# Input projection of a decoder layer: natural row order of w_in and x, first squares on ScalarE, small matmuls at TensorE's start

## The chip, the cores and the metric

The kernel runs on one core of a Trainium2 chip. The metric is the device time of one execution in microseconds; below, "the profiled execution" is one that the hardware profiler recorded.

## What is computed

One decoder layer for 256 tokens of 1024 numbers in float32, followed by a final RMSNorm. The part that the change touches is the first norm and what is projected from it:

```python
def rms_norm(x, g):
    xf = x.astype(jnp.float32)
    y = xf * lax.rsqrt(jnp.mean(xf * xf, axis=-1, keepdims=True) + EPS)
    return (y * g.astype(jnp.float32)).astype(x.dtype)

h = rms_norm(x, norm_mix[l])
z = h @ w_in[l]            # 1024 x 4648: qa, ka, va, qb, ckv, iq, ik, iw, ga, gb
...
x = x + (ga * oa + gb * ob) @ w_out[l]
x = x + memory_cross_attention(rms_norm(x, norm_x[l]), rms_norm(mem, mem_norm[l]), ...)
x = x + hier_moe(rms_norm(x, norm_moe[l]), ...)   # 32 experts, three 2 MB matrices each
return rms_norm(x, final_norm)
```

## The kernel before

The kernel is written as one block with a program for each engine; the order on every engine is the order of the code, and semaphores tie the engines together. SyncE issues all transfers, in one row. Weights of the front part go through a ring of three slots of 2 MB (`fill`), those of the experts through eleven slots, each filled again when its matmuls are done (`chunk_used`).

Projections are done in split precision: ScalarE rounds the weights of a job to `w_high` (`split_weights`, L1026), VectorE forms the rest `w_low` (`low_weights`, L405), and the normed activations are split in the same way into `h_high` (ScalarE, L1016) and `h_low` (VectorE, L1256). Each job is then three products. The first is `iq` (L660): 16 matmuls of w_high with h_high, 16 of w_low with h_high, 16 of w_high with h_low. Then come `ikw`, `ckv` and the others in the order of the list `JOBS`.

At the start, x's two tiles of 128 tokens are loaded, then the identity matrix (`ident`), the gain `norm_mix`, the iq weights, the ikw weights and small tables. Tile 0 is squared and summed by ScalarE (L1005), tile 1 by VectorE (L1245). GpSimd makes the inverse root of each (L1578, L1580). ScalarE scales tile 0 (L1009), VectorE tile 1 (L1249). TensorE turns both tiles in 16 transposes of 128x128 (`turn`, L561), tile 0 first; `turn_done` counts a block pair only when both tiles of it are turned. It then makes the bias-table product (L647) and begins iq.

The contraction index d is laid over partitions as d = 8 p + k, so that a partition's eight rows of w_in are neighbours in memory. To match it, the scaling of x writes with a permutation: element q*8 + k goes to k*128 + q. ScalarE does the same again for the experts late in the kernel, whose weights are laid out in this way too.

The experts' stage follows the attention parts: eight steps of four experts with twelve 2 MB units each.

Of the kernel before, what the change touches and what calls it, by code (L numbers as in the profile page):

```python
# [8 lines left out]
ALU = mybir.AluOpType  # L9
ACT = mybir.ActivationFunctionType  # L10
# [5 lines left out]
P = 128  # L16
# [138 lines left out]
def decoder_layer(nc, x, mem, rel_bias, final_norm, norm_mix, w_in, ckv_norm, w_uk, w_uv, w_oa, w_ob,  # L155
                  w_out, norm_x, mem_norm, wq_x, wk_x, wv_x, wo_x, norm_moe, w_group, b_group,
                  w_router, b_router, w1, w3, w2, consts, buckets, below, out):
    with ExitStack() as ctx:
# [3 lines left out]
        def sem(name):  # L162
            return ctx.enter_context(nc.semaphore(name))
# [75 lines left out]
        below_sb = probT[0:2 * HEADS, 1, 1, :]  # L239
        iwT = memory_kv_data[0:IDX_HEADS, 0:T]  # L240
# [35 lines left out]
        gain0_in = sem("gain0_in")  # L276
# [136 lines left out]
        def _(sp):  # L413
            def cols(c0, n):
                return w_in2.rearrange("(p k) n -> p k n", k=KD)[:, :, c0:c0 + n]
# [24 lines left out]
            sp.dma_start(gain[:, 0, :], norm_mix[0].rearrange("(p k) -> p k", k=KD)).then_inc(gain0_in, 16)  # L440
# [113 lines left out]
        def _(pe):  # L554
# [89 lines left out]
            pe.wait_ge(ident_in, 16)  # L644
            turn(xn, xn_set)
# [357 lines left out]
        def _(act):  # L1003
# [7 lines left out]

            def split_turned(n, b, g, high):

                act.wait_ge(turn_done, 4 * n + b + 1)
                for k in range(2 * b, 2 * b + 2):
                    m = act.activation(high[:, k, :], turned[:, k, :], ACT.Copy, scale=gain[:, g, k:k + 1])  # L1016
                m.then_inc(h_high_set, 1)
# [21 lines left out]
            act.wait_ge(x_in[0], 16)  # L1039
            square(x_sb[:, 0, :], 0, 0, xn[:, 0, :], squares[0])  # L1040
            act.wait_ge(rstd_set[0], 1)
            scaled(x_sb[:, 0, :], 0, 0).then_inc(xn_set[0], 1)
            act.wait_ge(gain0_in, 16)
            split_weights(0)
            for b in range(4):
                split_turned(0, b, 0, h_high)
# [182 lines left out]
        def _(dve):  # L1229
# [18 lines left out]
            def scaled(src, n):  # L1248
                return dve.tensor_scalar(xn[:, 1, :].rearrange("p (k q) -> p k q", k=KD),  # L1249
                                         src.rearrange("p (q k) -> p k q", k=KD), rstd[:, n, 1:2], None, ALU.mult)  # L1250

# [16 lines left out]
            dve.wait_ge(x_in[1], 16)  # L1268
            square(x_sb[:, 1, :], 0, xn[:, 1, :])
            dve.wait_ge(rstd_set[1], 1)  # L1270
            scaled(x_sb[:, 1, :], 0).then_inc(xn_set[1], 1)
            dve.wait_ge(gain0_in, 16)
            low_weights(dve, SPLITS[0])
            for b in range(4):
                split_turned(0, b, 0, h_high, h_low)
# [349 lines left out]
```

## Time and profile before

| | us |
|---|---|
| median of 3 runs | 723.22 |
| lowest and highest of them | 719.39, 723.78 |
| profiled execution | 722.28 |
| its span | 720.5 |
| TensorE busy in it | 518.2 |
| VectorE busy | 203.6 |
| ScalarE busy | 145.0 |
| GpSimd busy | 16.8 |

The span is from the first to the last recorded instruction; the profiled execution's own time is 1.78 us longer. PE is TensorE (PEld its weight loads), DVE VectorE, ACT ScalarE, POOL GpSimd, SP SyncE, and SPq and so on their sequencers. L12 is line 12 of the kernel. In the timeline, several equal instructions in a row are merged, with their count behind an x and the time of all of them; the bracket has the idle time before and what ended it. "DMA share" is the busy share of the 16 DMA engines; values a little above 1 come from the edges of a window.

### The profile page before, as it was taken

How to read it: one execution, taken by the hardware profiler on the slowest of the kernel's cores; microseconds unless marked ns; L12 is line 12 of the kernel's file. 1: busy time of each engine (PE TensorE's matmuls, PEld its weight loads, DVE VectorE, ACT ScalarE, POOL GpSimd, SP SyncE). 2: the span in 40 equal slices, each digit the busy share in tenths (PEclk: the TensorE clock that was granted, in tenths of full speed). 3: DMA queues.
4: the chain of work that ended last, by engine and by line, in shares of the span. 5: the costliest groups of instructions: out<-in, count | busy, mean ns of one | idle time of the engine just before them, and what ended most of it. 6: DMA issues, size and time to landing. Idle time of an engine off the chain costs nothing.

```text
span 720.5 us, 8729 instructions
## 1 busy us (share of the span) xinstructions
PE 518.2 (72%) x3798; PEld 328.3 (46%) x3798; DVE 203.6 (28%) x369; ACT 145.0 (20%) x248; POOL 16.8 (2%) x28
## 2 busy tenths in 40 slices
PE   4889999999879799795574474584575448357484
PEld 3789998898779654241131141141123114113121
DVE  4678566276775523010010010010000001001002
ACT  6444456254433422100000000000000000000002
POOL 1200001001000100000000000000000000000001
PEclk9989999999999999898797796798779779679787
DMA  8897533633379597999999999999999999999991
GB/s 288 261 353 256 177 117 117 234 118 117 118 272 409 213 372 270 430 428 427 428 427 430 427 428 429 426 428 427 428 427 429 427 428 428 428 428 427 420 390 74
DMA packets 48217, 244.21 MB, mean 339 GB/s; under 512 B 9072, under 2 KB 18480, under 8 KB 37424
## 3 DMA queue, kind: packets, MB, share of 16 engines
q1 hardware_dynamic: 48176, 243.62, 83.7%
q8 instruction: 32, 0.52, 0.3%
q14 instruction: 9, 0.07, 0.0%
HBM read 242.53 MB, written 4.22 MB: 342 GB/s over the span
## 4 chain that ended last, share of the span: by engine, by line
PE 48%; DMA 42%; DVE 4%; ACT 3%; issue 1%; SPq 1%; POOL 0%; POOLq 0%; PEldq 0%; DVEq 0%; ACTq 0%
PE ps L626 15%; DMA slots_late<-in_w 12%; PE ps L899 10%; DMA slots_own<-in_w 8%; DMA attn_data<-in_w 8%; PE ps L640 6%; PE ps L904 5%; DMA slot_spare<-in_w 4%; DMA slot_last<-in_w 4%; DMA slot_mixed<-in_w 4%; PE ps L608 2%; PE ps L971 1%; PE ps L913 1%; PE ps L561 1%; PE ps L660 1%
## 5 line engine op out<-in xcount | busy, mean ns | idle before, releaser
L899 PE MATMUL ps<-slots_own,x_sb 128*32 128x512 f32 x256 | 97.8, 672 | 20.2 <-DMA attn_data<-in_w 12.4
L899 PE MATMUL ps<-slots_late,x_sb 128*32 128x512 f32 x336 | 81.6, 675 | 41.6 <-DMA slots_own<-in_w 15.9
L405 DVE TENSOR_TENSOR w_low<-slots_own,w_high 128x2048 fp32r<-128x2048 f32 (+1 forms) x33 | 68.0, 2061 | 53.8 <-ACT w_high L1026 53.8
L1536 DVE TENSOR_TENSOR bqT<-ps,bqT 128x512 f32<-128x512 f32 x8 | 5.5, 691 | 237.6 <-ACT bqT L1203 237.6
L899 PE MATMUL ps<-slot_last,x_sb 128*32 128x512 f32 x112 | 61.0, 707 | 10.7 <-DMA slot_spare<-in_w 10.7
L904 PE MATMUL ps<-slots_own,vb 128*32 128x512 f32 x160 | 55.6, 711 | 15.7 <-DMA attn_data<-in_w 7.9
L1200 ACT ACTIVATE vb<-ps 128x256 f32<-128x256 f32 x8 | 3.1, 383 | 311.0 <-PE ps L941 311.0
L626 PE MATMUL ps<-h_high,w_high 128*128 128x256 f32 x224 | 64.8, 289 | 0.0
L626 PE MATMUL ps<-h_low,w_high 128*128 128x256 f32 x224 | 63.7, 284 | 0.0
L626 PE MATMUL ps<-h_high,w_low 128*128 128x256 f32 x224 | 63.6, 284 | 0.0
L1026 ACT ACTIVATE w_high<-slots_own 128x2048 fp32r<-128x2048 f32 (+1 forms) x33 | 56.1, 1700 | 23.4 <-PE ps L640 14.9
L899 PEld LDWEIGHTS ps<-slots_late,x_sb 128*32 128x32 f32 x336 | 21.1, 122 | 79.7 <-issue 79.7
L904 PE MATMUL ps<-attn_data,vb 128*32 128x512 f32 x128 | 45.0, 723 | 16.6 <-DMA slots_late<-in_w 8.4
L899 PE MATMUL ps<-slot_mixed,x_sb 128*32 128x512 f32 x80 | 45.9, 739 | 10.9 <-DMA attn_data<-in_w 10.9
L899 PE MATMUL ps<-attn_data,x_sb 128*32 128x512 f32 x160 | 45.1, 668 | 3.2 <-DMA slots_late<-in_w 3.2
L899 PE MATMUL ps<-slot_spare,x_sb 128*32 128x512 f32 x80 | 38.6, 711 | 10.9 <-DMA slots_own<-in_w 10.9
L626 PEld LDWEIGHTS ps<-h_high,w_high 128*128 128x128 f32 x224 | 43.4, 194 | 1.1 <-issue 1.1
L626 PEld LDWEIGHTS ps<-h_low,w_high 128*128 128x128 f32 x224 | 43.4, 194 | 0.2 <-issue 0.2
L626 PEld LDWEIGHTS ps<-h_high,w_low 128*128 128x128 f32 x224 | 43.3, 193 | 0.0
L899 PEld LDWEIGHTS ps<-slots_own,x_sb 128*32 128x32 f32 x256 | 23.0, 122 | 39.2 <-issue 39.2
L904 PE MATMUL ps<-slot_spare,vb 128*32 128x512 f32 x64 | 35.5, 718 | 7.2 <-DMA slots_own<-in_w 7.2
L1542 DVE COPY x_sb<-ps 128x512 f32<-128x512 f32 x8 | 5.5, 691 | 117.0 <-PE ps L904 117.0
(245 smaller groups left out, 976.0 us busy)
## 6 DMA issues: line engine op xcount, KB each, us to landing
slots_late<-in_w SPq DMA_DIRECT2D x27, 2048.0 KB, 34.9
slots_own<-in_w SPq DMA_DIRECT2D x26, 2048.0 KB, 34.9
attn_data<-in_w SPq DMA_DIRECT2D x18, 2048.0 KB, 33.3
slot_spare<-in_w SPq DMA_DIRECT2D x9, 2048.0 KB, 34.8
slots_own<-in_w_in SPq DMA_DIRECT2D x8, 2048.0 KB, 9.0
slot_last<-in_w SPq DMA_DIRECT2D x8, 2048.0 KB, 36.8
slot_mixed<-in_w SPq DMA_DIRECT2D x8, 2048.0 KB, 32.3
slots_own<-in_w_out SPq DMA_DIRECT2D x2, 2048.0 KB, 7.8
```

What stands on the lines that cost most here:

```text
L405: m = eng.tensor_tensor(low, src, high.bitcast(F32), ALU.subtract)
L561: m = pe.transpose(turned[:, k, t * P:(t + 1) * P], src[:, t, k * P:(k + 1) * P], ident)
L608: m = pe.matmul(o[:, i * n:(i + 1) * n], src[:, k, t * P:(t + 1) * P], w[:, k, c0:c0 + n], start=(k == 0), stop=(k == kk - 1))
L626: m = pe.matmul(o[:, i * T:(i + 1) * T], w[:, k, c], x_[:, k, :], start=(k + j == 0), stop=(k == kk - 1 and j == 2))
L640: m = pe.matmul(o[:, t * 256:(t + 1) * 256], x_[:, k, t * P:(t + 1) * P], w[:, k, :], start=(k + j == 0), stop=(k == KD - 1 and j == 2))
L660: m = pe.matmul(o[:, i * T:(i + 1) * T], w[:, k, i * P:i * P + P], x_[:, k, :], start=(i + k + j == 0), stop=(k == KD - 1 and j == 2), ski ...
L899: return pe.matmul(ps[SLOTS * e:SLOTS * e + SLOTS, 4 + matrix, :], xeT[:, k, SLOTS * e:SLOTS * e + SLOTS], w, start=(k == 0), stop=(k == K ...
L904: return pe.matmul(ps[SLOTS * e:SLOTS * e + SLOTS, 4 + c, :], actT[:, f, SLOTS * e:SLOTS * e + SLOTS], w, start=(f == 0), stop=(f == FC - ...
L913: m = pe.matmul(ps[:, 6 + k // 4, (k % 4) * P:(k % 4 + 1) * P], xn[:, t, k * P:(k + 1) * P], sel[:, t], start=(t == 0), stop=(t == TT - 1))
L971: m = pe.matmul(ps[:, 2 * t + c, :], selwT[:, t * P:(t + 1) * P], y_sb[:, 512 * c:512 * c + 512], start=False, stop=True, skip_group_check ...
L1026: m = act.activation(dst, src, ACT.Copy)
L1536: dve.tensor_tensor(act_sb, ps[:, 5, :].rearrange("p (q f) -> p f q", f=FC), silu_sb.rearrange("p (f q) -> p f q", f=FC), ALU.mult).then_i ...
```

## The change

The weights w_in are read with d = k*128 + p: a partition's eight rows now lie 128 rows apart. x is therefore scaled without a permutation. The gain must come in the same order; it is loaded as 8 rows of 128 into spare columns of a buffer (`gain_rows`), turned by TensorE to 128x8, and copied by VectorE to its place. ScalarE squares both tiles of x and scales tile 1; VectorE scales tile 0. TensorE does eight matmuls of the identity with itself as soon as that has landed; their results are not used.

```diff
+        gain_rows = memory_kv_data[0:KD, 512:512 + P]
...
             def cols(c0, n):
-                return w_in2.rearrange("(p k) n -> p k n", k=KD)[:, :, c0:c0 + n]
+                return w_in2.rearrange("(k p) n -> p k n", p=P)[:, :, c0:c0 + n]
...
-            sp.dma_start(gain[:, 0, :], norm_mix[0].rearrange("(p k) -> p k", k=KD)).then_inc(gain0_in, 16)
+            sp.dma_start(gain_rows, norm_mix[0].rearrange("(k p) -> k p", p=P)).then_inc(gain0_in, 16)
...
             pe.wait_ge(ident_in, 16)
+            for _ in range(8):
+                pe.matmul(ps[:, 6, 0:P], ident, ident, start=True, stop=True)
+            pe.wait_ge(gain0_in, 16)
+            pe.transpose(ps[:, 1, 0:KD], gain_rows, ident[0:KD, 0:KD]).then_inc(gain0_turned, 1)
             turn(xn, xn_set)
...
-            act.wait_ge(x_in[0], 16)
-            square(x_sb[:, 0, :], 0, 0, xn[:, 0, :], squares[0])
-            act.wait_ge(rstd_set[0], 1)
-            scaled(x_sb[:, 0, :], 0, 0).then_inc(xn_set[0], 1)
-            act.wait_ge(gain0_in, 16)
+            for t in range(TT):
+                act.wait_ge(x_in[t], 16)
+                square(x_sb[:, t, :], 0, t, xn[:, t, :], squares[t])
+            act.wait_ge(rstd_set[1], 1)
+            act.activation(xn[:, 1, :], x_sb[:, 1, :], ACT.Copy, scale=rstd[:, 0, 1:2]).then_inc(xn_set[1], 1)
             split_weights(0)
+            act.wait_ge(gain0_set, 1)
...
-            dve.wait_ge(x_in[1], 16)
-            square(x_sb[:, 1, :], 0, xn[:, 1, :])
-            dve.wait_ge(rstd_set[1], 1)
-            scaled(x_sb[:, 1, :], 0).then_inc(xn_set[1], 1)
-            dve.wait_ge(gain0_in, 16)
+            dve.wait_ge(rstd_set[0], 1)
+            dve.tensor_scalar(xn[:, 0, :], x_sb[:, 0, :], rstd[:, 0, 0:1], None, ALU.mult).then_inc(xn_set[0], 1)
+            dve.wait_ge(gain0_turned, 1)
+            dve.tensor_copy(gain[:, 0, :], ps[:, 1, 0:KD]).then_inc(gain0_set, 1)
             low_weights(dve, SPLITS[0])
+            dve.wait_ge(gain0_set, 1)
```

Line numbers of the changed kernel differ a little: turn is L562, the matmuls of the identity L647, the gain's transpose L649, the bias product L652, iq L665, the squares L1010, h_high L1022, w_high L1032, the scale of tile 1 L1049, that of tile 0 L1272, the copy of the gain L1274.

TensorE before, from its first matmul to the first of iq; `const` is the identity, `xn` the scaled x, and the bracket has what an instruction waits for:

```order
L561 MATMUL ps<-const,xn 128x128 [waits xn_set0,ident_in]
L561 MATMUL ps<-const,xn 128x128 x7
L561 MATMUL ps<-const,xn 128x128 [waits xn_set1]
L561 MATMUL ps<-const,xn 128x128 x7
L647 MATMUL ps<-slot_mixed,rel_sb 16x384 [waits tab_in]
L660 MATMUL ps<-h_high,w_high 128x256 [waits h_high_set]
```

and in the changed kernel:

```order
L647 MATMUL ps<-const 128x128 [waits ident_in]
L647 MATMUL ps<-const 128x128 x7
L649 MATMUL ps<-const,memory_kv_data 128x8 [waits gain0_in]
L562 MATMUL ps<-const,xn 128x128 [waits xn_set0]
L562 MATMUL ps<-const,xn 128x128 x7
L562 MATMUL ps<-const,xn 128x128 [waits xn_set1]
L562 MATMUL ps<-const,xn 128x128 x7
L652 MATMUL ps<-slot_mixed,rel_sb 16x384 [waits tab_in]
L665 MATMUL ps<-h_high,w_high 128x256 [waits h_high_set]
```

Two rows of identity matmuls and the gain's transpose now stand ahead of the transposes of x, which wait for the same two signals as before.

ScalarE before, from the load of its function table to the first two pieces of h_high; `ssq` is the sum of squares, `slots_own` holds the iq weights:

```order
L1005 ACT_TABLE_LOAD
L1005 ACTIVATE xn,ssq<-x_sb 128x1024 [waits x_in0]
L1009 ACTIVATE xn<-x_sb,rstd 128x1024 [waits rstd_set0]
L1026 ACTIVATE w_high<-slots_own 128x2048 [waits iq_in,gain0_in]
L1016 ACTIVATE h_high<-ps,gain 128x256 [waits turn_done]
L1016 ACTIVATE h_high<-ps,gain 128x256
```

and in the changed kernel, from the first square on:

```order
L1010 ACTIVATE xn,ssq<-x_sb 128x1024 [waits x_in0]
L1010 ACTIVATE xn,ssq<-x_sb 128x1024 [waits x_in1]
L1049 ACTIVATE xn<-x_sb,rstd 128x1024 [waits rstd_set1]
L1032 ACTIVATE w_high<-slots_own 128x2048 [waits iq_in]
L1022 ACTIVATE h_high<-ps,gain 128x256 [waits turn_done,gain0_set]
L1022 ACTIVATE h_high<-ps,gain 128x256
```

The second square has moved here from VectorE; the scale in this row is now that of tile 1 and waits for the second root; h_high waits for the gain's copy.

VectorE before, from its first large operation to the first piece of h_low:

```order
L1245 ISA xn,ssq<-x_sb 128x1024 [waits x_in1]
L1245 ISA ssq 128x1
L1249 TENSOR_SCALAR xn<-x_sb,rstd 128x1024 [waits rstd_set1]
L405 TENSOR_TENSOR w_low<-slots_own,w_high 128x2048 [waits split_high,gain0_in]
L1256 SCALAR_TENSOR_TENSOR h_low<-ps,gain,h_high 128x256 [waits h_high_set]
```

and in the changed kernel, from the same place in the program:

```order
L1272 TENSOR_SCALAR xn<-x_sb,rstd 128x1024 [waits rstd_set0]
L1274 COPY gain<-ps 128x8 [waits gain0_turned]
L406 TENSOR_TENSOR w_low<-slots_own,w_high 128x2048 [waits split_high]
L1259 SCALAR_TENSOR_TENSOR h_low<-ps,gain,h_high 128x256 [waits h_high_set,gain0_set]
L1259 SCALAR_TENSOR_TENSOR h_low<-ps,gain,h_high 128x256
```

The square and its read-out are gone, the scale is that of tile 0 and waits for the first root, and the copy of the gain stands ahead of w_low.

## Rows read from the trace of the kernel before

**Rows 1.** Windows of the whole span: us, busy time by engine, granted clock, DMA share, GB/s

```profile
10.00:12.00 2.00, 1.81 (x9) 1.84 (x10) 0.00 (x0) 1.80 (x2) 0.00 (x0) 1.00 1.00 334
38.00:42.00 4.00, 4.00 (x20) 4.00 (x21) 3.86 (x10) 2.24 (x7) 0.00 (x0) 0.50 1.06 403
300.00:500.00 200.00, 125.86 (x882) 49.53 (x874) 15.47 (x26) 5.00 (x10) 0.00 (x0) 0.83 1.01 428
```

**Rows 2.** Chain that ended last, later part: start us, us, what

```profile
37.88 3.67 PE ps L561 x16
...
260.13 0.44 PE ps L840 x4
...
322.65 26.87 DMA attn_data<-in_w
```

**Rows 3.** The same chain, first 21 us

```profile
4.85 1.16 ACT xn L1005 x2
...
6.45 1.43 POOL rstd L1580
...
7.90 2.15 ACT xn L1009
...
10.19 3.39 PE ps L561 x16
13.58 0.74 PE ps L647 x2
14.33 5.93 PE ps L660 x48
```

**Rows 4.** Timeline of VectorE and ScalarE, first 20 us: start us, us, operation, idle before

```profile
6.23 1.23 DVE L1245 CUSTOM_DVE_ANT_0 xn<-x_sb 128x1024 f32<-128x1024 f32 x1 [5.31 <-DMA x_sb<-in_x]
...
8.81 1.15 DVE L1249 TENSOR_SCALAR xn<-x_sb,rstd 128x1024 f32<-128x1024 f32 x1 [1.35 <-POOL rstd L1580]
...
10.24 1.91 ACT L1026 ACTIVATE w_high<-slots_own 128x2048 fp32r<-128x2048 f32 x1 [0.20 <-DMA slots_own<-in_w_in]
...
12.26 2.29 DVE L405 TENSOR_TENSOR w_low<-slots_own,w_high 128x2048 fp32r<-128x2048 f32 x1 [2.30 <-ACT w_high L1026]
12.60 3.02 ACT L1016 ACTIVATE h_high<-ps,gain 128x256 fp32r<-128x256 f32 x8 [0.44 <-PE ps L561]
...
14.47 3.22 DVE L1256 SCALAR_TENSOR_TENSOR h_low<-ps,gain,h_high 128x256 fp32r<-128x256 f32 x8
...
17.61 1.35 DVE L405 TENSOR_TENSOR w_low<-bqT,w_high 128x1024 fp32r<-128x1024 f32 x2
```

**Rows 5.** The same timeline, 26 to 32 us

```profile
29.22 1.14 ACT L1057 ACTIVATE slot_mixed<-slot_mixed,rstd 128x1024 f32<-128x1024 f32 x1
...
30.16 0.75 DVE L1288 TENSOR_SCALAR slot_mixed<-slot_mixed,rstd 128x1024 f32<-128x1024 f32 x1
...
30.82 0.17 DVE L1293 COPY iw<-ps 128x16 f32<-128x16 f32 x1
```

**Rows 6.** DMA issues from 1.5 to 2.7 us: KB each, median us to landing

```profile
slots_own<-in_w_in SPq DMA_DIRECT2D x1, 1024.0 KB, 7.6
...
const<-in_consts SPq DMA_DIRECT2D x1, 64.0 KB, 4.8
gain<-in_norm_mix SPq DMA_DIRECT2D x1, 4.0 KB, 4.5
```

**Rows 7.** Packets of all DMA queues, 8 to 10 us

```profile
DMA packets 1060, 0.35 MB, mean 174 GB/s; under 512 B 863, under 2 KB 1060, under 8 KB 1060
...
q1 hardware_dynamic: 1060, 0.35, 82.4%
```

**Rows 8.** DMA issues of the page and of the first 60 us

```profile
slots_own<-in_w_in SPq DMA_DIRECT2D x8, 2048.0 KB, 9.0
...
slots_own<-in_w_out SPq DMA_DIRECT2D x2, 2048.0 KB, 7.8
...
attn_data<-bias_rep_dram SPq DMA_DIRECT2D x1, 2048.0 KB, 11.7
```

More of the change, by code:

```diff
@@ L275, in decoder_layer @@
         x_in = [sem(f"x_in{t}") for t in range(TT)]
-        gain0_in = sem("gain0_in")
+        gain0_in, gain0_turned, gain0_set = sem("gain0_in"), sem("gain0_turned"), sem("gain0_set")
         small_in, tab_in, bias_out, bias_repeated, bias_in, fgain_in = (
@@ L1246, in square @@
                                          ssq[:, n, 1:2]).then_inc(squares[1], 1)
-            def scaled(src, n):
-                return dve.tensor_scalar(xn[:, 1, :].rearrange("p (k q) -> p k q", k=KD),
-                                         src.rearrange("p (q k) -> p k q", k=KD), rstd[:, n, 1:2], None, ALU.mult)
             def split_turned(i, b, g, high, low):
```

## The prediction

> **What bounds the kernel now.** I read the clock and windows first, then the chain of waits over the whole span, then the same chain and the timeline for the first 30 us, where every edit of the change lies. The windows show the expert stage [rows 1]: from 300 to 500 us the DMA engines are at a share of 1.01 and move 428 GB/s, while TensorE is busy for 125.86 of 200 us. The chain there is made of transfers of expert weights, such as the 26.87 us from 322.65 [rows 2]. So from about 320 us on the time is bytes over bandwidth, and nothing in this change touches those bytes. What the change can do is let the whole front part, and with it that stream, begin sooner or later. So I ask how far the first projection (iq) moves, and whether the shift is carried on.
>
> The start is one chain [rows 3]: x's tile 0 is squared on ScalarE (4.85 to 6.01), GpSimd takes the inverse root (to 7.88), ScalarE scales and permutes (7.90 to 10.05), TensorE turns both tiles (10.19 to 13.58), does the bias-table product (to 14.33), and then the 48 iq matmuls for 5.93 us, to 20.26: 0.1235 us each. The timeline shows what stands beside it [rows 4]: tile 1 squared on VectorE from 6.23, scaled from 8.81 for 1.15; the split of the iq weights on ScalarE from 10.24 for 1.91, released by their DMA; then ScalarE idle for 0.44 and h_high from 12.60, eight pieces in 3.02.
>
> **The scaling.** Without the permutation an op of the same shape, 128x1024 f32, takes 1.14 us on ScalarE and 0.75 on VectorE [rows 5], against 2.15 (with its hand-over, in the chain) and 1.15 in the permuted form [rows 3, 4]. Squares: ScalarE does tile 0 to 6.01 as before, then tile 1, which has landed by 6.23 (VectorE's start), at the 1.16 of tile 0's square with its read-out: to about 7.4. VectorE had it at 7.46, so nothing is lost, and GpSimd is on tile 0's root until 7.88 anyway. Tile 0 is now scaled by VectorE, from 7.90 to 8.65. Tile 1's root still comes at about 8.8, and ScalarE scales it from 8.81 to 9.95. Both tiles were ready at about 10.0 before: tile 0 gains 1.4 us, tile 1 nothing. ScalarE is free at 9.95 instead of 10.05, and the next thing it does waits for a DMA, so the shortened scale is mostly covered.
>
> **The DMA ahead of the iq weights.** These are issued at 2.58 and land 7.6 us later, 10.2 [rows 6], which is what released ScalarE at 10.24. One transfer ahead of them changes: the gain goes from 128 pieces of 32 bytes to 8 of 512. From 8 to 10 us, where most packets are small, 1060 packets took 82.4% of 16 engines for 2 us [rows 7], so 16 x 2 x 0.824 / 1060 = 25 ns each. 120 fewer are 120 x 25 / 16 = 0.19 us. The bounds are 0 (where that time is not on the last engine to finish) and 0.25 (then ScalarE's own 9.95 holds). I take 0.19, as the engines were nearly full: split from 10.03 to 11.94.
>
> **TensorE.** The identity is issued at 1.63 and lands after 4.8: 6.4. The eight new 128x128 matmuls go in two passes each, as the 16x384 product does, which shows as x2 [rows 3]. Nothing before them keeps TensorE busy. The price of a pass of 128 columns I take from transposes: 3.39 / 16 = 0.212 us at the start [rows 3], 3.67 / 16 = 0.229 at 37.88 and 0.44 / 4 = 0.11 at 260.13 [rows 2]. The windows grant 1.00 for 10 to 12 and 0.50 for 38 to 42 [rows 1], though the two paces are alike; I go by the pace, and both are the 1.2 GHz level. The bias product, 13.58 to 14.33, has 384 columns a pass in 0.37, so 0.12 for 128: by then the engine is at 2.4 GHz, after having been busy since 10.19. So the eight matmuls take 16 x 0.212 = 3.4 us, 6.4 to 9.8, and behind them the engine is fast. Between, x's tile 0 waits from 8.65 to 9.8, but a turned block needs both tiles, and tile 1 comes at 9.95. The gain (2.10 + 4.5 = 6.6 [rows 6]) is turned and copied to SBUF between. A copy of 128x16 from PSUM took 0.17 us; the longest op of those rows took 1.14 [rows 5]. Between these bounds it is done by 11.1 at the latest, and it is due only when h_high starts, at 11.9: nothing. Transposes: tile 0 from 9.9 to 10.8, tile 1 to 11.7, first pair of blocks at 11.0, bias product to 12.4. TensorE is now done before ScalarE can read it; its 3.39 is off the chain.
>
> **What is late next.** ScalarE: split to 11.94, h_high from 11.97 instead of 12.60 to 14.99, at 0.755 for a pair of pieces. A pair feeds four matmuls, 4 x 0.1235 = 0.49, so the first 16 iq matmuls are now paced by ScalarE, the last four starting at 15.1: the sixteen end at 15.58. Before: 14.33 + 16 x 0.1235 = 16.31. Gain 0.73. The other 32 need w_low, which follows the split on VectorE (12.26 + 2.29 before, 0.2 sooner now: 14.3), and h_low, 3.22 for eight pieces right behind (to 17.5; the first are there when the second sixteen end, at 17.5) [rows 4]: in time. iq ends at 19.53 in place of 20.26. The ikw weights, w_low for which were done at 18.96 before [rows 4], are done at 18.8: in time. Without the DMA term the gain is 0.49.
>
> **Carried on?** From 20.26 us to the expert stream the chain is TensorE, with single steps of ScalarE and VectorE, and each waits for a neighbour's work; no transfer ends a wait in it. The slots for expert weights are freed by those same jobs. So I let the whole 0.73 through.
>
> **The sum.** The profiled execution took 722.28 us, 1.78 more than its span of 720.5. 722.28 - 0.73 = 721.55, and I say 721.6. The three runs have a median of 723.22 and lie 4.4 us apart, six times this gain. About 1% (7 us) is what a measurement of this kernel can tell from no change, and no step here has a tenth of it.
>
> **Rivals.** (B) The change doesn't do what it says on TensorE: the eight matmuls leave it at 1.2 GHz. Then the sixteen transposes run from 9.9 to 13.3, the bias product to 14.05 or later, and iq starts at 14.1: 0.2 gained, 722.1. For it: the pace in the rows became fast only behind all sixteen transposes, and a little less work might not do; against it: the eight matmuls are sixteen passes of the same size, in a row. The Trainium skill, TensorE: Matmul & The Clock Gate, section "Why this matters for your kernels", advises to warm the engine with matmuls first; by it B does not occur, and the rows of the bias product agree.
> (C) Slower: the new row order makes the transfer of w_in slow. Before, a partition's eight pieces are from neighbouring rows; now they are 128 rows apart. The place is the landing of the iq weights. From above: a 2048 KB transfer took 9.0 us from w_in, 11.7 us from the repeated bias, also in 1 KB pieces with a skew over rows [rows 8], a factor of 1.3. Then iq lands at 2.58 + 7.6 x 1.3 = 12.5, the split ends at 14.4, h_high at 17.4, the sixteen at 18.0 in place of 16.31: 1.7 lost, 724.0. It decides from a landing at 10.76 (10.76 + 1.91 + 0.03 + 3.02 + 0.59 = 16.31), a factor of 1.08. Against it: w_out, read in the new order already, took 7.8 [rows 8].
> The Trainium skill, DMA: Bandwidth & Descriptors, section "Latency and other measured facts", reports that transfers slow down where rows are a large power of two apart, 207 GB/s at 512 KiB and 164 at 2 MiB. The eight pieces are now 2.38 MB apart, near that but no power of two; an estimate by the page's ratio of 1.26 would be a landing at 12.2 and a time of 723.7.
> (D) The gain is there at 20 us and is swallowed before the expert stream, by a transfer that SyncE issues no sooner than before: 722.3. For it: all transfers stand in SyncE's one row, and its position at each is its own, so one that is late by itself gives the whole gain back; against it: no transfer ends a wait in the chain between 10 us and the stream.
>
> **How the numbers follow.** Main case 60%, B 14%, C 10%, D 16%. All of them lie within 1%; for more than 1% an effect outside these steps, or a disturbed set of runs, is needed: I leave 5% for faster and 4% for slower, 91% for the same. The cases alone span 721.5 to 724.0. The runs of one kernel lie between 719.39 and 723.78, so I shift this by the gain and take 718.4 to 724.8.
>
> **What would show it.** Right: permuted scales gone, ops of 0.75 and 1.14 in their place; eight matmuls from 6.4 for 3.4 us, transposes at 0.11; the iq split at 10.0 still released by its DMA; no idle time on ScalarE before h_high; h_high from 12.0; the first iq matmuls waiting for h_high; iq done at 19.5; the stage from 300 us at 428 GB/s, begun 0.7 sooner. Wrong: transposes at 0.21 (B), the iq split later than 10.8 (C), the expert stream begun no sooner (D), or a difference of several us, which would have to come from a stage that this change doesn't touch.

## The result, and the profile after

The changed kernel has a median of 717.98 us over 20 runs (717.14 to 721.41); the kernel before, run beside it, 720.63 (719.07 to 724.58). The ratio is 0.9959, 95% interval 0.9943 to 0.9974: 2.95 us less, between 1.9 and 4.1. The forecast was 0.73 us less, 721.6 us, with a range of 718.4 to 724.8. The change went the way that was forecast, but 717.98 us lies 0.4 us below the range: the gain is four times the one worked out, and even the near end of its interval is 2.6 times it. The question for the experiments is where the other 2 us come from.

The profiled execution took 720.43 us with a span of 718.6, so it is one of the longer ones of its kernel. Its timeline, all engines, first 20 us (start us, us, operation, idle before), answers to [rows 3, 4]:

```profile
4.24 1.06 ACT L1010 ACTIVATE xn<-x_sb 128x1024 f32<-128x1024 f32 x1 [2.24 <-DMA x_sb<-in_x]
...
5.80 3.40 PE L647 MATMUL ps<-const 128*128 128x128 f32 x16 [5.80 <-DMA const<-in_consts]
...
6.43 0.75 DVE L1272 TENSOR_SCALAR xn<-x_sb,rstd 128x1024 f32<-128x1024 f32 x1 [5.50 <-POOL rstd L1583]
...
7.90 1.15 ACT L1049 ACTIVATE xn<-x_sb,rstd 128x1024 f32<-128x1024 f32 x1 [1.16 <-POOL rstd L1583]
...
9.29 1.97 PE L562 MATMUL ps<-const,xn 128*128 128x128 f32 x16
...
9.79 1.91 ACT L1032 ACTIVATE w_high<-slots_own 128x2048 fp32r<-128x2048 f32 x1 [0.74 <-DMA slots_own<-in_w_in]
...
11.23 0.81 PE L652 MATMUL ps<-slot_mixed,rel_sb 32*16 32x384 f32 x2
11.61 3.00 ACT L1022 ACTIVATE h_high<-ps,gain 128x256 fp32r<-128x256 f32 x8
...
12.48 2.92 PE L665 MATMUL ps<-h_high,w_high 128*128 128x256 f32 x16 [0.44 <-ACT h_high L1022]
...
17.15 2.08 PE L665 MATMUL ps<-h_low,w_high 128*128 128x256 f32 x16
```

The scales take 0.75 and 1.15 us in place of 1.15 and 2.15. The identity matmuls stand ahead of the transposes, which take 1.97 us in place of 3.39. No idle time stands before h_high, and the first sixteen iq matmuls, 2.92 us, wait for ScalarE. The last sixteen begin at 17.15 and are issued in 1.92, so iq ends at 19.07.

The chain of waits of the same execution answers to [rows 2]:

```profile
12.48 6.75 PE ps L665 x48
...
36.84 3.67 PE ps L562 x16
41.37 23.71 PE ps L627 x192
65.08 11.52 PE ps L641 x96
...
321.55 26.94 DMA attn_data<-in_w
...
705.53 3.63 PE ps L976 x8
```

and its windows to [rows 1] (us, busy time by engine, granted clock, DMA share, GB/s):

```profile
300.00:500.00 200.00, 124.83 (x878) 49.28 (x870) 15.48 (x26) 5.00 (x10) 0.00 (x0) 0.83 1.01 428
...
38.00:42.00 4.00, 4.00 (x20) 4.00 (x19) 3.86 (x11) 2.73 (x8) 0.00 (x0) 0.50 1.05 400
```

Between the first profiles of the two kernels the expert stream begins 1.10 us sooner (322.65 to 321.55), and its rate is the same 428 GB/s. But one pair of executions can't settle it. The first profile of before has x's tile 0 there at 4.85; four more (below) have it at 4.07 to 4.19, and the three of the changed kernel at 4.07 to 4.24, so about 0.6 of this shift is the luck of one execution.

### The profile page after: what moved, and what is told of

It reads as the page before. It is cut to its first block, busy times and chain, and to the rows that moved or that the text cites. A ratio compares the mean times of both kernels' runs of the same rounds, so it can differ in the third digit from the quotient of the medians.

```text
span 718.6 us, 8763 instructions
## 1 busy us (share of the span) xinstructions
PE 522.8 (73%) x3815; PEld 330.9 (46%) x3815; DVE 202.2 (28%) x368; ACT 145.1 (20%) x250; POOL 15.2 (2%) x28
## 4 chain that ended last, share of the span: by engine, by line
PE 48%; DMA 42%; DVE 4%; ACT 3%; issue 2%; SPq 1%; POOL 0%; POOLq 0%; PEldq 0%; DVEq 0%; ACTq 0%
PE ps L627 15%; DMA slots_late<-in_w 12%; PE ps L904 11%; DMA slots_own<-in_w 8%; DMA attn_data<-in_w 8%; PE ps L641 6%; PE ps L909 5%; DMA slot_last<-in_w 4%; DMA slot_spare<-in_w 4%; DMA slot_mixed<-in_w 4%; PE ps L609 2%; PE ps L918 1%; PE ps L976 1%; DMA slots_own<-in_w_in 1%; PE ps L665 1%
## 5 line engine op out<-in xcount | busy, mean ns | idle before, releaser
L904 PE MATMUL ps<-slots_late,x_sb 128*32 128x512 f32 x336 | 84.2, 700 | 42.4 <-DMA slots_own<-in_w 16.4
L904 PE MATMUL ps<-slot_last,x_sb 128*32 128x512 f32 x112 | 63.7, 734 | 10.7 <-DMA slot_spare<-in_w 10.7
L1032 ACT ACTIVATE w_high<-slots_own 128x2048 fp32r<-128x2048 f32 (+1 forms) x33 | 56.1, 1700 | 24.5 <-PE ps L641 14.9
```

Of the source, the lines that this page charges most:

```text
L904: return pe.matmul(ps[SLOTS * e:SLOTS * e + SLOTS, 4 + matrix, :], xeT[:, k, SLOTS * e:SLOTS * e + SLOTS], w, start=(k == 0), stop=(k == K ...
L1032: m = act.activation(dst, src, ACT.Copy)
```

## The experiments

The times are means over all timed runs, with the standard error. The ratio compares a kernel with the runs of before in its own set; over all its runs before has 721.4. Its six sets have means of 721.0 to 722.1, each with an error of 0.3 to 0.5, so a difference between kernels of two sets has to be well above that to count by itself. The sets are: the change; the four kernels from no_small to engines_only; both repeats, small_only and keep_busy_all; keep_busy_gaps; gaps_before, mem_gap_before and gaps_no_small; tiny and tiny_gaps.

| kernel | runs | mean us | ratio to before, 95% interval |
|---|---|---|---|
| change, first set | 20 | 718.69 ± 0.34 | 0.9959 (0.9943 to 0.9974) |
| change, once more | 12 | 718.53 ± 0.45 | 0.9972 (0.9953 to 0.9991) |
| before, once more | 8 | 720.75 ± 0.82 | 0.9999 (0.9970 to 1.0027) |
| no_small | 12 | 720.44 ± 0.35 | 0.9989 (0.9974 to 1.0004) |
| old_rows | 12 | 718.76 ± 0.47 | 0.9964 (0.9944 to 0.9984) |
| layout_only | 12 | 720.16 ± 0.59 | 0.9986 (0.9963 to 1.0008) |
| engines_only | 12 | 721.40 ± 0.29 | 0.9993 (0.9975 to 1.0011) |
| small_only | 12 | 718.22 ± 0.30 | 0.9961 (0.9942 to 0.9980) |
| tiny | 12 | 720.77 ± 0.47 | 0.9987 (0.9967 to 1.0007) |
| keep_busy_all | 11 | 718.63 ± 0.28 | 0.9973 (0.9955 to 0.9991) |
| keep_busy_gaps | 11 | 716.94 ± 0.21 | 0.9940 (0.9919 to 0.9961) |
| gaps_before | 12 | 719.37 ± 0.33 | 0.9963 (0.9943 to 0.9982) |
| mem_gap_before | 12 | 719.18 ± 0.29 | 0.9972 (0.9953 to 0.9991) |
| gaps_no_small | 12 | 721.08 ± 0.27 | 0.9991 (0.9973 to 1.0008) |
| tiny_gaps | 8 | 718.26 ± 0.31 | 0.9940 (0.9917 to 0.9963) |

### The parts of the change

**no_small**: the changed kernel without the eight identity matmuls.

```diff
-            for _ in range(8):
-                pe.matmul(ps[:, 6, 0:P], ident, ident, start=True, stop=True)
```

> The changed kernel without the eight matmuls of the identity. The first theory is that the whole gain is the earlier start of iq, which the landing of the iq weights sets (9.79 us in the changed kernel's trace, 10.24 before), and that these matmuls add nothing to the time: the transposes of tile 0 would start at about 6.8 to 7.2, at 0.21 us each, tile 1 from about 9.1, so the first turned pair is there by 9.6 and all are done by 10.9; h_high starts within 0.1 us of 11.6, iq ends at 19.2 as in the changed kernel, and the ratio to before stays at 0.996. The rival is that the matmuls' early work is what pays: then iq ends at 19.6 or later and the ratio is 0.998 or nearer to 1.

**engines_only**: the squares and scales on the engines of the changed kernel, the layout of before, no identity matmuls (its diff is those lines of the change alone).

> The old row order, the old gain transfer and the permuted scales; but both squares and the scale of tile 1 on ScalarE and the scale of tile 0 on VectorE, and without the eight matmuls. Tile 1 is then scaled permuted on ScalarE for 2.1 us from 8.8 or a little sooner: to 10.9. The split of the iq weights starts at 10.9 and h_high at 12.9, in place of 12.60: iq ends at 20.5, 0.3 us later than before, ratio 1.000. A theory that the squares on one engine are what pays expects iq to end at 19.8 or sooner and a ratio of 0.998.

**layout_only**: the new row order with the gain turned, the engines of before, no identity matmuls.

> The new row order, the gain loaded in 8 rows and turned, no permutation in the scales; but the squares and scales on the engines of before, and without the eight matmuls. If the earlier landings (of x and of the iq weights) come from the small gain transfer of 128 pieces being gone, x's tile 0 is there at 4.2 to 4.3 and the iq weights at 9.8 as in the changed kernel, h_high starts at 11.7, iq ends at 19.3, ratio 0.996. If they were chance of one execution, x lands at 4.8 and the iq weights at 10.2, iq ends at 19.8, ratio 0.999.

**old_rows**: the changed kernel, where w_in alone is read in the old order. Its rows then don't belong to those of x and of the gain, so the projections have other values; the amount of work is the same.

```diff
-                return w_in2.rearrange("(k p) n -> p k n", p=P)[:, :, c0:c0 + n]
+                return w_in2.rearrange("(p k) n -> p k n", k=KD)[:, :, c0:c0 + n]
```

> The changed kernel with w_in read in the old row order (the values of the projections are then other ones, the amount of work is the same). Theory one, the row order has no price: the iq weights land at 9.8, iq ends at 19.2, ratio 0.996. Theory two, the new row order makes the transfers of w_in faster: the iq weights land at 10.0 to 10.2, iq ends at 19.5 or later, ratio 0.998 or more. Theory three, it makes them slower and something else hid it: landing at 9.6 or sooner, ratio 0.995.

Without the eight matmuls 720.44 us are left, which before can't be told from. The new engines alone give nothing, the new layout alone at most a little (1.2 us, inside its interval). TensorE's timeline in no_small (start us, us, operation, idle before) shows what the eight matmuls do:

```profile
7.05 3.83 PE L562 MATMUL ps<-const,xn 128*128 128x128 f32 x16 [0.87 <-DVE xn L1270]
11.32 1.45 PE L650 MATMUL ps<-slot_mixed,rel_sb 32*16 32x384 f32 x2 [0.43 <-DMA slot_mixed<-in_below]
12.70 3.54 PE L663 MATMUL ps<-h_high,w_high 128*128 128x256 f32 x16
16.08 2.08 PE L663 MATMUL ps<-h_high,w_low 128*128 128x256 f32 x16
17.99 2.08 PE L663 MATMUL ps<-h_low,w_high 128*128 128x256 f32 x16
```

The bias product takes 1.45 us, in place of 0.81 in the change, and sixteen iq matmuls 3.54 in place of 2.92. The pace is that of the 1.2 GHz level until well into iq: the first sixteen start 0.21 us apart on average (12.70 to 16.08), the next sixteen 0.12. This is read from the pace alone, for the windows grant 1.00 from 12 to 20 us here as in every other execution. iq ends at 19.91, although ScalarE had begun h_high at 11.58. In engines_only the same rows read 1.46 and 3.78, and iq ends at 21.34. The prediction did not count this: without early work the faster pace comes at a different moment in different executions, and in some of them iq itself is slow.

old_rows, at 718.76, has the whole gain. The DMA view of each kernel, from 2.4 to 2.9 us (KB, us to landing), shows the price of the row order; of the changed kernel

```profile
slots_own<-in_w_in SPq DMA_DIRECT2D x1, 1024.0 KB, 7.2
```

and of old_rows

```profile
slots_own<-in_w_in SPq DMA_DIRECT2D x1, 1024.0 KB, 6.3
```

This transfer too differs between executions. Where x was there by 4.26 us, seven profiles in the old order have 6.2 to 6.5 and seven in the new order 6.8 to 7.3. Where x came at 4.5 us or later, the old order has 7.3, 7.4 and 7.6 (the last is that of [rows 6]), the new one 7.6 to 7.8. So the new order costs it 0.7 us in the first kind and 0.3 in the second. In old_rows the split starts at 8.85 in place of 9.79, but its transposes took 3.02 us and ended last, so h_high began only at 12.09. The earlier weights waited for TensorE.

### The eight matmuls alone, and later waits filled

**small_only**: before, with nothing but these two lines ahead of the transposes.

```diff
+            for _ in range(8):
+                pe.matmul(ps[:, 6, 0:P], ident, ident, start=True, stop=True)
```

> The kernel before with the eight matmuls of the identity ahead of the transposes and nothing else. Theory one, they bring TensorE to its upper level ahead of the transposes: 16 transposes in 1.8 to 2.2 us in place of 3.4, h_high follows the split of the iq weights without a wait, 0.45 us sooner, and the ratio is 0.998 to 0.999. Theory two, they also keep later stretches at the upper level and carry most of the change's 2.9 us: ratio 0.996 to 0.997. Theory three, without the other edits they do nothing: ratio 1.000.

**a_again** and **b_again**: the changed kernel and the one before, unedited.

> The changed kernel once more, for a second profile and more times. Its traces and those of four others show that one program runs the stretches 34 to 42 us, 204 to 216 us and the last 15 us at either clock level of TensorE. Theory one: the change is worth 1.1 us (the shift of iq's end in the first two profiles) and the rest of the 2.9 us measured was luck in which level these stretches got; then this mean stands 1 to 1.5 us below that of before, ratio 0.998 to 0.999. Theory two: the change is really worth some 2.7 us; then the ratio is 0.996 again.

> The kernel before once more, for a second profile. In the first, x's tile 0 was there at 4.85 us; in five other kernels, one of them with the same row of transfers up to the iq weights, at 4.0 to 4.24. If 4.85 was chance of one execution, it is there at 4.1 to 4.3 now, the scales end at 9.4 to 9.8, h_high starts at about 12.0 and iq ends at about 19.7: the kernel before is then normally 0.6 us faster in the front than its first profile, and the change's own part of the front is only 0.5 us. If not, x lands at 4.8 again.

**keep_busy_all**: the changed kernel, with identity matmuls also ahead of later waits of TensorE: fourteen ahead of the turning of the memory (35 us), six ahead of each of the four waits for the merged heads (200 to 216 us), eight ahead of the last slice of the expert stream.

> The changed kernel with more matmuls of the identity, where TensorE waits: 14 ahead of the turning of mem (a gap of 3.2 us), 6 ahead of each of the four pairs of blocks of the output projection (gaps of 1.4 and 2.3 us), 8 ahead of the last unit of the experts (2.1 us). If the two levels of TensorE's clock in these stretches make the spread of the times, then 38 to 42 us, 208 to 216 us and 705 to 710 us are granted 1.00, mem is turned in 1.8 us, the last eight matmuls take 3.6, the times spread over less than 2 us where they spread over 4 to 5, and their mean is 716, 2 to 3 us below the changed kernel, ratio 0.992 to 0.994. If the spread comes from the transfers, it stays at 4 us and the mean at 718.5 or above.

The two repeats confirm the first set: 718.53 and 720.75. small_only has the whole gain with two lines: 718.22, 2.8 ± 0.4 below before in the same set (721.00). Its TensorE timeline:

```profile
5.77 3.79 PE L646 MATMUL ps<-const 128*128 128x128 f32 x16 [5.77 <-DMA const<-in_consts]
9.45 2.74 PE L561 MATMUL ps<-const,xn 128*128 128x128 f32 x16
12.11 0.81 PE L649 MATMUL ps<-slot_mixed,rel_sb 32*16 32x384 f32 x2
12.86 2.53 PE L662 MATMUL ps<-h_high,w_high 128*128 128x256 f32 x16
```

iq ends at 19.05. TensorE in b_again beside it:

```profile
9.39 3.65 PE L561 MATMUL ps<-const,xn 128*128 128x128 f32 x16 [9.39 <-ACT xn L1009]
12.97 0.81 PE L647 MATMUL ps<-slot_mixed,rel_sb 32*16 32x384 f32 x2
13.71 2.17 PE L660 MATMUL ps<-h_high,w_high 128*128 128x256 f32 x16
```

There iq ends at 19.56. keep_busy_all gained nothing over the change (718.63). Its chain of waits (start us, us, what) says why; L568 is the filler:

```profile
198.95 1.92 ACT w_high L1040
...
203.33 1.58 PE ps L568 x12
204.91 0.71 PE ps L645 x6
...
211.06 9.35 PE ps L645 x78
```

The fillers themselves end last here, and the 78 matmuls of the output projection begin 12.1 us after ScalarE's split. In small_only, without them, it is 9.0 (198.47 to the first row below):

```profile
207.50 11.09 PE ps L640 x78
```

The fillers save 1.74 us of the 78 matmuls and cost 3.1. **keep_busy_gaps** therefore fills only the first of the four (six) and the last (ten):

```diff
+            def keep_busy(n):
+                for _ in range(n):
+                    pe.matmul(ps[:, 6, 0:P], ident, ident, start=True, stop=True)
...
+            keep_busy(14)
             pe.wait_ge(relu_set, 2)
             turn(mem_sb, mem_scaled)
...
                 if k % 2 == 0:
+                    keep_busy({0: 6, 6: 10}.get(k, 0))
...
                     for f in range(FC):
+                        if f == FC - 1:
+                            keep_busy(8)
```

> The changed kernel with matmuls of the identity where TensorE waits, this time fitted to the gaps: 14 ahead of the turning of mem, 6 ahead of the first and 10 ahead of the fourth pair of blocks of the output projection, 8 ahead of the last unit of the experts. The run before this with 6 ahead of every pair had 1.00 granted everywhere up to 240 us but ran 0.8 us late at 210 us, because the added matmuls were longer than the gaps. If the clock level of these stretches is what spreads the times, the chain is now 1.5 us or more ahead of the changed kernel's mean at 250 us, the mean is 717.0 to 717.8 and the spread under 3 us. If the level there matters little, the mean stays at 718.5.

There the 78 begin 10.3 us after the split and take 9.35: 1.3 us spent for 1.74. The kernel takes 716.94 us, 1.7 ± 0.35 below the change over both its sets (718.63) and 0.9940 of before (0.9919 to 0.9961): it beats both. Its windows:

```profile
34.00:42.00 8.00, 8.00 (x72) 7.89 (x71) 6.27 (x12) 7.31 (x14) 0.70 (x1) 1.00 1.01 357
204.00:216.00 12.00, 12.00 (x105) 12.00 (x104) 6.04 (x6) 2.55 (x2) 0.00 (x0) 1.00 1.03 411
```

The same windows of the changed kernel's first profile:

```profile
34.00:42.00 8.00, 5.16 (x24) 5.16 (x25) 6.31 (x12) 6.24 (x12) 0.70 (x1) 0.62 0.85 291
204.00:216.00 12.00, 8.32 (x56) 7.95 (x56) 7.00 (x8) 2.88 (x3) 0.00 (x0) 0.86 1.03 405
```

TensorE is idle for 2.84 us of the first stretch there (8 - 5.16) and 3.68 of the second, and works at a granted 0.62 and 0.86; filled, both are at 1.00. The times of keep_busy_gaps also lie closer (716.12 to 718.69), where before has 5.5 us from lowest to highest in the 20 runs of its first set.

### More executions of the two kernels

A single profile shows one draw of all this, so before was profiled three more times and the change once more, unedited.

> A further profile of the kernel before. Two theories on what the change gives beyond the 0.95 us by which iq ends sooner in the second profiles of both (18.62 against 19.56). One: without early work TensorE comes to its upper level at a moment that differs from execution to execution, from 12.8 to 18.0 us in five profiles so far, and where that is late the iq matmuls run at half pace, at a cost of up to 2 us; then some of these looks show iq ending at 20 us or later with x landed at 4.1. Other: iq ends at 19.6 within 0.2 in each, and the rest of the gain lies behind 33 us.

> As the look before it: theory one has some of these profiles of the kernel before with iq ending at 20 us or later, theory two has all within 0.2 us of 19.6 and the difference behind 33 us, in the stretches 34 to 42 and 208 to 216 us.

> A further profile of the changed kernel, beside the looks at the kernel before. With the eight matmuls ahead, theory one expects iq to end between 18.6 and 19.6 each time (the end of the transposes is all that the level can move), so less spread than before the change; theory two expects the same spread as before the change there, and fewer or shorter stretches at half clock from 34 to 216 us.

> A further profile of the kernel before: iq is expected to end at 19.5 to 19.8 with x landed at 4.1, and the stretch from 33 to 65 us to take 30.9 or 32.3 us. A value of 29.5 there would show that the kernel before also has executions without the half clock, and so that the changed one has only more of them.

Five executions of before stand against five of kernels with the eight matmuls and no filler elsewhere (three of the change, small_only, old_rows). From the chain of waits of each, us:

| | iq ends | stage at 65 us begins | expert stream begins | rest | whole |
|---|---|---|---|---|---|
| before | 20.10 | 66.14 | 322.65 | 399.63 | 722.28 |
| b_again | 19.56 | 64.16 | 319.20 | 400.93 | 720.13 |
| b_look1 | 19.48 | 65.44 | 321.83 | 399.65 | 721.48 |
| b_look2 | 19.78 | 64.44 | 319.39 | 399.33 | 718.72 |
| b_look3 | 19.77 | 64.30 | 319.28 | 401.17 | 720.45 |
| mean | 19.74 | 64.90 | 320.47 | 400.14 | 720.61 |
| change | 19.07 | 65.08 | 321.55 | 398.88 | 720.43 |
| a_again | 18.62 | 63.17 | 318.19 | 400.71 | 718.90 |
| a_look1 | 19.01 | 63.81 | 319.61 | 398.30 | 717.91 |
| old_rows | 19.58 | 62.78 | 317.89 | 399.44 | 717.33 |
| small_only | 19.05 | 62.26 | 317.35 | 400.73 | 718.08 |
| mean | 19.07 | 63.42 | 318.92 | 399.61 | 718.53 |

The difference of the means is 0.67 at the end of iq, 1.48 at 65 us, 1.55 at the stream, 2.08 at the end. For the three executions of the change alone iq ends at 18.90, 0.84 sooner, of which 0.15 is x that landed sooner (4.13 against 4.28): what the prediction worked out, 0.73, is there. The next 0.8 comes between 20 and 65 us. In all five executions of before the granted clock from 34 to 42 us is 0.64 to 0.79, in the other five 0.62, 0.79, 0.79, 1.00 and 1.00; here before's first profile and small_only:

```profile
34.00:42.00 8.00, 4.76 (x36) 4.36 (x30) 5.40 (x11) 6.24 (x13) 0.89 (x2) 0.69 1.01 372
...
34.00:42.00 8.00, 5.17 (x45) 5.17 (x46) 6.32 (x12) 7.27 (x14) 0.70 (x1) 1.00 0.99 367
```

The chain of b_again, where it is below 1, is

```profile
37.34 3.35 PE ps L561 x16
41.13 23.03 PE ps L626 x192
64.16 11.52 PE ps L640 x96
```

and of the changed kernel's first profile 3.67 and 23.71 for the same two pieces (above): from the end of iq to the stage at 65 us the chain takes 46.0 us in that one and in the two of before that are granted 0.64 and 0.69, 44.5 to 44.8 in the five granted 0.79, and 43.2 in the two at 1.00. Four more kernels have neither the eight matmuls nor a filler here: no_small, engines_only and layout_only with 45.8, 46.0 and 44.7, and tiny (below) with 43.2. So the short form occurred in two of five executions with the eight, and in one of nine without.

### Which stretch carries it

**gaps_before**: before, with the later fillers of keep_busy_gaps alone (the last diff, without the early eight). **mem_gap_before**: before, with only the fourteen ahead of the turning of the memory:

```diff
+            keep_busy(14)
             pe.wait_ge(relu_set, 2)
             turn(mem_sb, mem_scaled)
```

> The kernel before, with matmuls of the identity only where TensorE waits later on: 14 ahead of the turning of mem, 6 and 10 in the output projection, 8 ahead of the last unit. The changed kernel with the same has a mean of 716.9. Theory one, what the eight early matmuls give beyond the front lies in these stretches: with them filled, the kernel before stands only 0.7 us (the front) above that, 717.4 to 718.0. Theory two, it lies elsewhere: then it stands 2 to 2.7 us above, at 719 or more.

> The kernel before with the 14 matmuls ahead of the turning of mem and nothing else. From 33 to 65 us the chain took 32.3, 30.9, 32.2 and 30.9 in four profiles of the kernel before, by how long the half clock lasted after 36 us, and 29.5 where it did not come. If this stretch is the main seat of the spread, it takes 29.5 now and the mean is 719.0 to 719.6, 2 us below before, ratio 0.997. If not, the mean stays above 720.5.

**gaps_no_small**: keep_busy_gaps without the early eight.

> The changed kernel with the later gaps filled and without the eight early matmuls. Without the filled gaps these eight were worth 1.8 us (720.44 against 718.6). Theory one, that worth lay in the later stretches and a bit in the front: now only the front's part is left, up to 0.8 us, and the mean is 717.0 to 717.8. Theory two, it lay elsewhere: the mean is 718.7.

gaps_before gains 2.1 us on before's mean in its set (721.49) and mem_gap_before 2.3 ± 0.4: the fourteen matmuls at 35 us are enough for it, and the other fillers add nothing that shows. But gaps_before stays 2.4 ± 0.4 above keep_busy_gaps, with the later waits filled in both. These two differ in the whole change and not in the eight matmuls alone. TensorE's timeline in mem_gap_before shows the worst front of all:

```profile
9.82 3.65 PE L561 MATMUL ps<-const,xn 128*128 128x128 f32 x16 [9.82 <-ACT xn L1014]
13.40 1.46 PE L651 MATMUL ps<-slot_mixed,rel_sb 32*16 32x384 f32 x2
14.79 3.74 PE L664 MATMUL ps<-h_high,w_high 128*128 128x256 f32 x16
18.37 2.08 PE L664 MATMUL ps<-h_high,w_low 128*128 128x256 f32 x16
20.29 2.08 PE L664 MATMUL ps<-h_low,w_high 128*128 128x256 f32 x16
```

This is before's own front, unedited, in another execution: the bias product at 1.46 in place of 0.81 in b_again, sixteen iq matmuls in 3.74 in place of 2.17, and iq ends at 22.21, where the five executions in the table have 19.48 to 20.10. In each of the six kernels with the filler at 35 us the chain takes 43.2 us from the end of iq to the stage at 65 us, so whatever the front gains or loses is passed on in full.

gaps_no_small, at 721.08, is 4.1 us above keep_busy_gaps, more than any theory gave it. Most of that lies at the very end, a thing of its own (last section).

### Is it the work, or only the instructions?

The eight matmuls also shift all later code of TensorE. **tiny** is the changed kernel with the same count of instructions and next to no work in the eight; **tiny_gaps** does the same to keep_busy_gaps.

```diff
-                pe.matmul(ps[:, 6, 0:P], ident, ident, start=True, stop=True)
+                pe.matmul(ps[0:1, 6, 0:1], ident[:, 0:1], ident[:, 0:1], start=True, stop=True)
```

> The changed kernel with the eight early matmuls cut to one row and one column each: as many instructions, next to no work. Theory one, the eight pay by bringing TensorE to its upper level: then this is like the changed kernel without them, mean 720.4, iq ends at 19.5 to 20.5, first time at the upper level at 12.5 us or later. Theory two, they pay by moving the instruction stream: then it is like the changed kernel, mean 718.6.

> The kernel with the later gaps filled, and the eight early matmuls cut to one row and one column. If the 3.1 us stall ahead of the last matmul came from the place of the code, it is gone with the instructions back, and the mean is 717.9 to 718.2: 1.0 us above the 716.9 with the full early matmuls, the part that the front gives. If the stall is there again, the mean is 721; if the mean is 716.9, the early matmuls' work is worth nothing once the gaps are filled.

tiny has 720.77, 2.1 ± 0.5 us above the change (718.63) with the same instructions. In its timeline of TensorE a pass of the transposes takes 0.24 us, in place of 0.12 in the change:

```profile
6.41 0.54 PE L647 MATMUL ps<-const 128*1 128x1 f32 x16 [6.41 <-DMA const<-in_consts]
...
7.85 3.84 PE L562 MATMUL ps<-const,xn 128*128 128x128 f32 x16 [0.70 <-DVE xn L1272]
11.62 0.93 PE L652 MATMUL ps<-slot_mixed,rel_sb 32*16 32x384 f32 x2
13.10 2.93 PE L665 MATMUL ps<-h_high,w_high 128*128 128x256 f32 x16 [0.55 <-ACT h_high L1022]
```

This execution, at 717.33 the fastest of its twelve, lost nothing by it: its sixteen iq matmuls wait for ScalarE as in the change, and iq ends 14.85 us after x is there, where the three executions of the change have 14.55 to 14.94. The evidence is in the times. tiny_gaps is 1.3 ± 0.4 above keep_busy_gaps, and its iq takes 3.78 us for the first sixteen.

Both comparisons are between sets. Beside its own runs of before (mean 722.1, the highest of the six sets) tiny is 1.3 ± 0.6 us faster, where the change and small_only are 2.5 to 2.9 faster than theirs; and tiny_gaps has the same ratio as keep_busy_gaps, 0.9940. So the runs favour the work of the eight matmuls over their place in the code, by tiny more than by tiny_gaps, but how much of the gain is the work's is not settled: by its mean beside its own before, tiny keeps about half.

## Why the prediction had the way of the gain right and its size wrong

**Bound, and the way of the gain.** Right: the stream runs at 428 GB/s in both kernels, and what is gained ahead of it is kept. D falls: the difference is 0.67 at 20 us and 1.55 at the stream.

**The scaling.** Right: 0.75 and 1.15 us, and covered; engines_only at 721.40 shows that the move between engines alone is worth nothing.

**The DMA term, -0.19.** Wrong in sign. The short pieces of the gain are gone, but the transfer of w_in itself takes 0.7 us longer in the new order in like executions (6.8 to 7.3 against 6.2 to 6.5). Rival C had the direction right and the size too large: a factor of about 1.1, and landings at 9.3 to 9.8 in the change, short of the 10.76 from which it would decide. The Trainium skill, DMA: Bandwidth & Descriptors, section "Latency and other measured facts", has 207 against 164 GB/s for a row pitch of 512 KiB and of 2 MiB; its ratio of 1.26 has the right sign here, and the measured 1.1 decides. No cost in the whole time shows: old_rows, without it, took 718.76, the change 718.63.

**TensorE.** Right in kind: the eight matmuls took 3.4 to 3.8 us, the transposes leave the chain, and ScalarE paces the first sixteen in two of the three executions of the change. B as a whole falls, since the transposes never ran wholly at 0.21. But "behind them the engine is fast" is not certain: they took 1.97 us in two executions of the change and 2.33 in the third, and 2.48 to 3.02 in the other four kernels with the eight matmuls. A part of B's cost does occur.

**The step that failed** is "Carried on?", with "So I let the whole 0.73 through". The sum has one gain, that of the first projection, and puts everything behind it at nothing; that TensorE's pace behind it differs between executions was given no term, though [rows 1] grant 0.50 for 38 to 42 us. The two added lines of small_only alone gave 2.8 us, so about 2 us of the gain stand in no term of the sum. In the table the difference grows from 0.67 us at the end of iq to 1.48 at 65 us and 2.08 at the end. Whether the eight matmuls cause this growth is open (below).

**The term that was too small** is that of the first projection: "Before: 14.33 + 16 x 0.1235 = 16.31. Gain 0.73." It took one execution's pace for the kernel's, and it is the smaller part of the miss. Before's front without early work ended iq at 19.48 to 20.10 in five executions, and at 20.53 and 22.21 in two more (gaps_before, mem_gap_before, whose front is the same). The mean of these seven is 20.20, that of the change with and without later fillers (19.07, 18.62, 19.01, 19.55, 19.12) is 19.07: 1.1 us, of which 0.2 is again x landing sooner, so 0.9 in place of 0.73. The Trainium skill, TensorE: Matmul & The Clock Gate, section "What's actually happening", says that the number of slow matmuls at the start differs between runs of one kernel, and puts the whole penalty below 1% of a typical span. Here the eight matmuls gave 0.4% of the time, which agrees, and that is nearly the whole result.

**What stays open.** The front accounts for about 1 us of 2.8 (the mean over both sets of the change, 718.6, against 721.4). The profiles put another 0.8 between 20 and 65 us, where the chain ran through at 1.00 in two of five executions with the eight matmuls and in one of nine without. That is chance or a consequence of the earlier start, and so few executions don't settle it. mem_gap_before shows only what this stretch can be worth, 2.3 ± 0.4. The last 0.5, behind the begin of the stream, is less than that part varies by itself (398.30 to 401.17), and goes by the clock at the end of the stream (last section). That the eight matmuls bring the gain is shown by small_only. That it is by their work is made likely by tiny, and by which stretch they give more than the first microsecond is not shown.

**The chances.** All cases lay within 1%, and so did the result. The range of 718.4 to 724.8 is about as wide as the runs of one kernel; the two medians of the change, 717.98 and 718.33, lie just under it. A part of that is the base: the sum starts from one execution of 722.28, and before's median beside the change is 720.63, so of the 3.6 us between 721.6 and 717.98 the base has 1.65 and the gain the rest.

## What to carry to other kernels

Where TensorE waits for a few microseconds just ahead of work on the path, try filling the wait with matmuls whose result nobody reads, but only where the wait is longer than the filler: 14 of them at 35 us gave 2.3 us, while 6 ahead of each of four waits cost 3.1 us to save 1.74. Price TensorE's pace at a stage that follows a wait from several executions, not one: a stage that one profile shows at 2.17 us took 3.74 in another of the same code. When a change has several parts, run each alone: here two added lines carried nearly all of it, and the new row order cost its transfer 0.7 us.

## What the runs showed of the hardware

The spread of one kernel's times, 5 us, has visible parts. Each of these goes by the granted clock in that execution. From the end of iq to 65 us the chain takes 43.2, about 44.6 or 46.0 us, at 1.00, 0.79 and 0.62 to 0.69 from 34 to 42 us. The last eight matmuls of the sum take 3.63 us at 1.00 (the last row of the changed kernel's chain above) or, at a granted 0.79, as the chain of before's first profile has it,

```profile
707.62 4.58 PE ps L971 x8
```

The column "rest" of the table follows the clock of the two microseconds ahead of these eight: 398.3 and 398.9 us where 1.00 is granted there, 399.3 to 399.7 at 0.62 to 0.74, and 400.7 to 401.2 at 0.50. Both groups have executions at 0.50 and at the levels between, and mem_gap_before, without the eight matmuls, has 1.00 and 398.8, so this part of the difference need not be the change's.

An execution that is late at one of these places can be early at another, so the whole time of one profile says little about one stage.

gaps_no_small lost 3.1 us to something else. Its last two rows on TensorE are

```profile
707.41 0.16 PE L1010 MATMUL ps<-const 128*1 128x1 f32 x1 [0.82 <-issue]
710.68 0.16 PE L1010 MATMUL ps<-const 128*1 128x1 f32 x1 [3.10 <-issue]
```

The two passes of one small matmul stand 3.27 us apart, with nothing waited for that the profile shows. In tiny_gaps, which has eight more matmuls in its code and the same end, the row is

```profile
708.84 0.19 PE L1012 MATMUL ps<-const 128*1 128x1 f32 x2 [0.70 <-issue]
```

and the stall is gone. From the last matmul of the sum to the end of the span gaps_no_small takes 12.4 us and the nineteen other executions 8.3 to 9.5. That this is the fetch of the next piece of code, and depends on where it falls, fits both rows but wasn't tried by itself. If the stall is in every execution, and not only in the profiled one, it is three of the 4.1 us between gaps_no_small and keep_busy_gaps, and tiny_gaps is the cleaner comparison.
